# Extra fp32r matmuls of own tokens between the small matmuls of a hybrid decoder step

## What was changed

A function `fill` issues one more fp32r matmul: 84 rows of own-token activations (XA) against 512 columns of XA. Its product goes into the bank of the last block that ended before the present step, after that block was copied out; nobody reads it. It stands after each of the first three column groups in `outputs` and in `att_values`, between the tiles in `scores`, and after each of the first two `mixed_tokens` of a group. By the program's schedule it is issued 24 times in `outputs`, 16 in `scores`, 12 in `mixed_tokens` and 6 in `att_values`, 58 in all.

```diff
--- before.py
+++ after.py
@@ -678,6 +678,18 @@
 
         @block.tensor
         def _(pe):
+            at_step = [0]
+
+            def fill(n=1):
+
+                kept = [b for b, e in BLOCK_END.items() if e < at_step[0]]
+                if not kept or at_step[0] >= BLOCK_END[BMO] - 6:
+                    return
+                pe.wait_ge(S("block_kept"), max(kept) + 1)
+                for _ in range(n):
+                    pe.matmul(PB[max(kept) % 2][0:2 * T, :], XA[:, 0, :], XA[:].rearrange("p t n -> p (t n)")[:, 0:CW], start=True, stop=True,
+                              skip_group_check=True)
+
             def one_sum(sem, n=T):
 
                 pe.matmul(SUM[:, 0:n], ones[:], half[:, 0:n], start=True, stop=True).then_inc(sem, 1)
@@ -812,6 +824,8 @@
                         mm = pe.matmul(VB[1 + e % 2][:, k * HPG * NPR:k * HPG * NPR + nh * NPR], gtok[:, b, f:f + P],
                                        PT[:, b, 0:nh, :], start=(b == 0), stop=(b == 1))
                 mm.then_inc(S("tokens_mixed"), 1)
+                if e < 2:
+                    fill()
 
             def mixed_values(i, st):
 
@@ -909,6 +923,8 @@
                                                      (P, kS[:, u, P:2 * P], qq[:, u, 0:2 * NPR], (HPG + 2 * j) * NPR, 2 * NPR),
                                                      (2 * L, ks2[:, u, :], q_in[:, u, NPR:T], 3 * HPG * NPR + j * L, L)):
                             mm = pe.matmul(KB[0][0:rows, at:at + n], keys, q, start=(first and at == 0), stop=last, skip_group_check=True)
+                        if u < nt - 1:
+                            fill()
                 mm.then_inc(S("scores_done"), 1)
 
             def outputs(g):
@@ -932,6 +948,8 @@
                         st = s0[:, t, c] if gla else s0[:, 0, c]
                         mm = pe.matmul(VB[0][:, at + NPR:at + T], st, q_sample[g % 2][:, t if gla else j, :], start=False,
                                        stop=(t == 1 or not gla), skip_group_check=True)
+                    if j < 3:
+                        fill()
                 mm.then_inc(S("outputs_done"), 1)
                 if state:
                     for t in range(nt):
@@ -995,6 +1013,8 @@
                         for t in range(MT):
                             mm = pe.matmul(VB[1][:, d * T + c0:d * T + c1], val[:, t, b * MD + d * P:b * MD + (d + 1) * P], prT[:, t, c0:c1],
                                            start=(t == 0), stop=(t == MT - 1))
+                    if d < 3:
+                        fill()
                 mm.then_inc(S("att_done"), 1)
 
             def norm_sum(k):
@@ -1002,6 +1022,7 @@
                 one_sum(S("norm_summed"))
 
             def after(i):
+                at_step[0] = i
                 for what, arg in PE_AT[i]:
                     if what == "merge":
                         merge(arg, STEPS[BLOCK_END[arg]]["width"])
```

## What the kernel has to compute

```python
h = rmsnorm(x, p['norm_mix_g'])
z = h @ p['w_in']
gq, gk, gv, gg, ga, hq, hf, hi, hg, mix_a, mix_b = jnp.split(z, offsets, axis=-1)
...
o_gla, s_gla_new = chunked_gated_linear_attention(gla_q, gla_k, gla_v, gla_log_a, s_gla)
o_gla = head_gated_norm(o_gla, p['gla_norm_g'], gg)
...
o_hgrn, s_hgrn_new = chunked_gated_linear_attention(h_q, h_k, h_i, h_log_f, s_hgrn)
o_mix = jax.nn.sigmoid(mix_a) * o_gla + jax.nn.sigmoid(mix_b) * o_hgrn
x = x + (o_mix @ p['w_out']).astype(x.dtype)
hx = rmsnorm(x, p['norm_xattn_g'])
mq = (hx @ p['w_mem_q']).reshape(B, L, MEM_HEADS, MEM_DH)
sc = jnp.einsum('blhd,bmhd->bhlm', mq, mem_k).astype(jnp.float32) * (MEM_DH ** -0.5)
mo = jnp.einsum('bhlm,bmhd->blhd', jax.nn.softmax(sc, axis=-1), mem_v)
x = x + (mo.reshape(B, L, D_MODEL) @ p['w_mem_o']).astype(x.dtype)
u = rmsnorm(x, p['norm_ffn_g']) @ p['w_ffn_up']
...
x = x + (act @ p['w_ffn_down']).astype(x.dtype)
```

## The kernel as it stood

| what | before |
|---|---|
| time, median of 3 runs | 1456.86 us (1456.06 to 1461.89) |
| span of the profiled execution, slowest core (2) | 1438.8 us |
| spans of the other cores | 1418.7 to 1437.6 us |
| TensorE (PE) matmul busy | 1281.1 us, 89% of the span |
| VectorE (DVE) busy | 1042.8 us, 72% |
| ScalarE (ACT) busy | 789.7 us, 55% |
| chain that ended last | PE 56%, DVE 18%, DMA 16%, ACT 7%, issue 3% |
| mean DMA rate | 272 GB/s |
| mean granted TensorE clock, core 2 | 0.931 |

### Profiler output for the unedited kernel

How to read it: one execution, slowest core, us unless ns; L and a number is a source line. 1 busy time by engine, 2 the same in 40 slices (tenths; PEclk the granted TensorE clock), 3 DMA queues, 4 the chain that set the end, 5 groups by cost and what they waited for, 6 DMA issues and landing times.

```text
span 1438.8 us, 16892 instructions; the slowest of 8 cores (1418.7 to 1438.8 us)
## 1 busy us (share of the span) xinstructions
PE 1281.1 (89%) x6864; PEld 941.6 (65%) x6864; DVE 1042.8 (72%) x1112; ACT 789.7 (55%) x798; POOL 20.5 (1%) x39
## 2 busy tenths in 40 slices
PE   4999999889998999899999999889688888887776
PEld 1666868667695979778899777657444454454433
DVE  6465895775878698877666766545678888887777
ACT  3344554564656474675633655544556656565655
POOL 0000000000000000000000000100000000000000
PEclk9999999888998999899999999988889999998999
DMA  9956775776968576876745986996999999999994
GB/s 284 321 190 220 244 240 203 256 252 206 297 209 286 177 283 229 274 257 245 264 148 186 348 290 242 292 303 233 320 327 341 344 337 345 341 325 340 346 341 198
DMA packets 56996, 391.42 MB, mean 272 GB/s; under 512 B 6940, under 2 KB 7936, under 8 KB 12048
## 3 DMA queue, kind: packets, MB, share of 16 engines
q1 hardware_dynamic: 53192, 373.90, 75.7%
q0 software_dynamic: 3728, 16.45, 3.6%
HBM read 385.46 MB, written 4.87 MB: 271 GB/s over the span
## 4 chain that ended last, share of the span: by engine, by line
PE 56%; DVE 18%; DMA 16%; ACT 7%; issue 3%; DVEq 0%; SPq 0%; ACTq 0%
DMA raw<-in_w_rest 13%; DVE wL L1382 11%; PE B L738 6%; PE B L735 6%; PE B L755 6%; PE B L756 5%; PE B L759 5%; ACT wH L1075 4%; PE B L783 3%; PE B L784 3%; PE B L793 3%; DMA raw<-in_w_heads 3%; PE B L872 2%; PE B L812 2%; PE B L726 2%
## 5 line engine op out<-in xcount | busy, mean ns | idle before, releaser
L1382 DVE TENSOR_TENSOR wL<-raw,wH 128x2048 fp32r<-128x2048 f32 (+1 forms) x336 | 757.6, 2277 | 224.8 <-ACT wH L1075 223.9
L1075 ACT ACTIVATE wH<-raw 128x2048 fp32r<-128x2048 f32 (+1 forms) x336 | 632.3, 1899 | 211.1 <-DMA raw<-in_w_rest 78.5
L738 PE MATMUL B<-wL,XA 128*84 128x512 f32 (+1 forms) x692 | 201.4, 415 | 20.0 <-DVE wL L1382 19.3
L735 PE MATMUL B<-wH,XA 128*84 128x512 f32 (+1 forms) x692 | 202.2, 416 | 19.0 <-ACT wH L1075 13.9
L738 PEld LDWEIGHTS B<-wL,XA 128*84 128x84 f32 x692 | 108.2, 161 | 89.9 <-DVE wL L1382 37.5
L735 PEld LDWEIGHTS B<-wH,XA 128*84 128x84 f32 x692 | 103.5, 160 | 73.1 <-ACT wH L1075 19.0
L755 PE MATMUL B<-hH,wH 128*128 128x264 f32 x384 | 99.0, 294 | 0.0
L756 PE MATMUL B<-hL,wH 128*128 128x264 f32 x384 | 97.7, 291 | 0.0
L872 PEld LDWEIGHTS B<-stack,Z 84*128 84x128 f32 x428 | 61.0, 211 | 38.7 <-ACT Z L1075 20.2
L872 PE MATMUL B<-stack,Z 84*128 84x42 f32 x428 | 60.6, 296 | 24.4 <-ACT Z L1075 14.0
L726 PE MATMUL B<-raw,hN 128*42 128x512 f32 (+1 forms) x152 | 71.4, 620 | 9.7 <-DMA raw<-in_w_heads 9.7
(11 more groups left out here) (270 smaller groups left out, 1638.7 us busy)
## 6 DMA issues: line engine op xcount, KB each, us to landing
raw<-in_w_rest SPq DMA_DIRECT2D x187, 1024.0 KB, 17.8
raw<-in_w_heads SPq DMA_DIRECT2D x160, 1024.0 KB, 7.1
raw<-in_w_rest SPq DMA_DIRECT2D x8, 768.0 KB, 20.9
xa<-in_xa SPq DMA_DIRECT2D x1, 2112.0 KB, 11.7
gtok<-in_xtok POOLq DMA_DIRECT2D x1, 2048.0 KB, 15.3
s0g<-in_s_gla POOLq DMA_DIRECT2D x4, 512.0 KB, 7.1
out_gla_s<-s0g POOLq DMA_DIRECT2D x4, 512.0 KB, 2.9
mem<-in_mem POOLq DMA_DIRECT2D x1, 2048.0 KB, 16.5
```

Source lines behind the costliest of these rows:

```text
L735: pe.matmul(dst, X[:, q * QK + k, :], wh[:, k, :], start=(q == 0 and k == 0), stop=False)
L738: mm = pe.matmul(dst, X[:, q * QK + k, :], wl[:, k, :], start=False, stop=(st["last"] and k == QK - 1))
L1075: return act.activation(dst, src, ACT.Copy, scale=scale)
L1382: return dve.tensor_tensor(dst, x, y, op)
```

## Measured

The edit cost 0.9% of the run time.

The changed kernel takes 1471.03 us (median of 5 runs), the kernel before 1456.86 us. The ratio is 1.009 with a 95% interval of 1.0054 to 1.0125, so it is slower by about 13 us; both ends of the interval mean slower by more than 0.5%. Runs in which the cores of a whole die were disturbed are left out of all ratios, though not out of these medians, and such cores out of the means over cores (two of eight in the profiles of the waits alone and of the repeated run, four of eight in that with 64 columns, none in the others).

What follows compares the result with a forecast made beforehand. The prediction took TensorE to set the pace from 120 to 800 us: 16 us of added matmuls against 24 us of clock regained made 8 to 9 us less, 1448 us, with 1430 to 1471 us in 8 of 10 cases.

Steps and rivals of the forecast that it cites:

- TensorE sets the pace where the change acts: From 120 to 800 us, where nearly all additions stand, TensorE is busy 643.75 of 680 us, with short waits.
- The price: On TensorE, 58 added matmuls at 0.23 us each at full clock, 0.45 us at the lower level: about 16 us.
- Half of the drops of the clock stay away and 24 us come back: In 120 to 800 us, full-width work in the small-matmul series keeps away half the drops: 24 of 48 us return.
- The waits of TensorE swallow some of the added time: Where TensorE waits afterwards for VectorE's AX (1.59 us at 316 us), some of the added time disappears; no total given.
- The named other side: Waits and narrow matmuls set the drops, 58 matmuls paid in full, VectorE delayed: 1473 us; slower by over 0.5%: 0.25.

## Looking back

### Why the prediction was wrong

**The main cause.** The change puts 58 more matmuls of 512 columns on TensorE, which sets the pace in that stage, and they cost their own time in full. One costs 0.195 us more at 46 places, in the series of small matmuls (outputs, scores and attention values), and 0.227 us at the 12 places in the mixed tokens: 11.7 us together, of the 13 us by which the kernel got slower. They bought no clock. TensorE's clock has an upper level (2.4 GHz) and a lower one (1.2 GHz); eight executions of the changed kernel lost about as much full-speed time to the clock as fourteen of the kernel before on the same chip, 106.5 beside 106.2 us per core, and the other 12.1 us of their 12.5 us longer cores are the matmuls. Two more measurements show it. With the 58 matmuls moved out of the series, to between the 256-column matmuls of the memory keys, where the clock was at its upper level for the most part, the kernel was slower by nearly the same 12.0 us (ratio 1.0083, 1.0046 to 1.012). With the waits for the copied-out block kept and the matmuls left out it was not slower (0.9968, 0.9916 to 1.002).

**TensorE sets the pace where the change acts.** Right. The matmuls' own time came out at the end of the stage: the last matmul of the memory keys, at 777 us in the kernel before, started 13.6 us later on the mean of the cores. Up to there stand 52 of the 58, with 10.5 us of own time, and 6 us more at the lower clock level, which count half.

**The price, put at 0.23 to 0.45 us each and 16 us in all.** Somewhat high: 11.7 us in all. At the upper level one costs 0.195 us in a series, less than the 0.23 us among others of its width: on one core it takes 0.28 us to the next start, but the two small matmuls behind it take 0.14 us to theirs, where they took 0.23 us before.

**Half of the drops of the clock stay away and 24 us come back.** This is the step that failed. The lost full-speed time was real, about 45 us of 120 to 800 us on the mean of the cores, and the drop read on one core, at 320 us, did get shorter: the granted clock of those ten microseconds rose from 0.66 to 0.83. But the half was a guess from one drop on one core. Over the stage and the eight cores nothing came back: the mean granted clock in 120 to 800 us was 0.934 before and 0.930 after. Some clock does come back at higher doses. With two extra matmuls at each place the cores lost 12.5 us less to the clock over the whole kernel, and the rest of it was 27.0 us longer (three executions); with four it was 17.6 us less and 48.8 us longer (one execution). So the matmuls cost more than twice what the clock gave back, and the kernel was slower by 18 us with two (ratio 1.0123, 1.0076 to 1.0171) and by 35 us with four (1482.4 beside 1447.2 us).

**The waits of TensorE swallow some of the added time.** Not seen in the sum: measured once more, the change's delay without the clock's part was 12.1 us, for 11.7 us of own time. On one core the wait for VectorE's AX at 316 us did shrink, from 1.59 to 0.78 us.

**The named other side, drops unchanged, matmuls paid in full and outputs and scores late for VectorE, at 1473 us.** With 58 matmuls the first two are what happened, at a price 4 us lower: 1471.03 us. Its reason, that the waits and the narrow matmuls alone set the drops, is not shown, as the clock did move with two and four matmuls at a place. No cost of late outputs and scores shows beside the matmuls' own time.

What stays open: with 64 columns instead of 512 the matmuls' own time falls to 4.8 us, yet the kernel took 1.0066 times as long (1.0031 to 1.0101). Its cores were 10.1 us longer, of which 5.7 us were lost to the clock and 4.4 us are the matmuls; in the four executions that loss was 102.3 to 113.4 us beside 98.0 to 103.0 us before, which chance may still explain. Where each drop comes from, one by one, was not tried either.

### What to carry to other kernels

Work that is put in only to hold TensorE's clock is paid on the engine that is the bottleneck, at once and in full; before adding it, compare its whole price with half of the lower-level time that it can remove, over all cores. A drop that gets shorter on one core proves little: here the cores of one execution had between 72 and 126 us at the lower level, and the mean moved by only 6 us with the change. The means over all cores and several executions told more than the profiles. The check is cheap: put the same extra work where the clock has next to nothing to gain, and see whether the time differs.

### What the runs showed of the hardware

- The time at the lower clock level differs between cores that run the same program with the same shapes: 72 to 126 us up to the end of the memory keys in one execution of the kernel before. By the Trainium skill, page "TensorE: Matmul & The Clock Gate", section "Part 1: The HAM clock gate (the "warmup" mystery)", the activity window of the clock gate is free-running and is not reset when a kernel starts. The spread in this trace fits that, but no run here shows that it is the reason.
- The clock fell to its lower level while TensorE had no idle time: in the changed kernel, core 2 waited last before 316.03 us, then ran matmul after matmul (own-token pieces, an outputs series with 8 and 42 columns and three extra ones of 512, four matmuls of 16 rows), and the piece that began at 325.93 us ran mostly at the lower level (1.72 us to the next matmul, 0.92 us at the upper one). So to be without a wait was not enough to keep the upper level; which of the matmuls ahead of the fall it hung on, no run separates.
- The granted clock in 120 to 800 us, mean of the eight cores of one profile each, was 0.934 with no extra matmul, 0.930 with one of 512 columns at a place, 0.944 with two and 0.948 with four.
- A matmul of 512 fp32r columns in a series of others costs 0.23 us at the upper level, 0.220 us more among the matmuls of 256 columns of the memory keys, and 0.195 us more where its neighbours are small fp32 ones. By the Trainium skill, same page, section "Wait — 56ns, not 53.3ns?", matmuls of 512 columns are 215.7 ns from start to start on the warm array; the 0.23 us of this trace lie within 0.02 us of that.
